# A depthwise convolution accumulated in PSUM, with two gate banks and 25 early taps, in a token mixer ahead of an expert stage

**Trace summary.** One profiled execution on the slowest core, in us unless ns is written; L12 is line 12 of the kernel. 1 busy time (PEld: TensorE's weight loads), 2 busy tenths in 40 slices (PEclk: granted clock), 3 DMA queues, 4 the chain that ended last, 5 costly groups with the idle time before them and its releaser, 6 DMA issues.

```text
span 586.4 us, 7835 instructions
## 1 busy us (share of the span) xinstructions
PE 519.3 (89%) x3030; PEld 378.2 (65%) x3030; DVE 278.9 (48%) x462; ACT 168.0 (29%) x267; POOL 189.1 (32%) x104
## 2 busy tenths in 40 slices
PE   6999996499849999999988999999898979999752
PEld 3799986499839999999975553535262525363231
DVE  3999999958993644442177120202020200201066
ACT  5524453323214534435341220202020201111024
POOL 2766794515544667655402001000000010001002
PEclk8899998789978999999998999999899988999886
DMA  8894444222430534545449497999999999999932
GB/s 262 229 336 141 161 139 130 91 90 91 145 125 1 161 123 166 171 133 191 200 166 421 194 426 318 423 421 421 420 420 421 423 419 421 421 401 383 350 81 89
DMA packets 55832, 148.41 MB, mean 253 GB/s; under 512 B 5430, under 2 KB 39941, under 8 KB 43488
## 3 DMA queue, kind: packets, MB, share of 16 engines
q1 hardware_dynamic: 53463, 145.54, 65.8%
q0 software_dynamic: 2016, 2.41, 1.1%
q10 hardware_dynamic: 320, 0.01, 0.0%
HBM read 141.16 MB, written 12.10 MB: 261 GB/s over the span
## 4 chain that ended last, share of the span: by engine, by line
PE 60%; DVE 20%; issue 11%; DMA 5%; ACT 2%; DVEq 1%; SPq 1%; POOLq 0%
PE bank L831 18%; PE bank L864 8%; PE bank L808 6%; PE bank L598 6%; PE bank L600 6%; PE bank L599 6%; DVE cacc L1340 5%; DMA wgu<-choice_rows 2%; DVE merged L1369 2%; PE bank L734 2%; PE bank L735 2%; PE bank L736 2%; DMA x_tok<-in_x_sample 1%; DMA choice_rows<-y_out,slot_row 1%; DVE invc L1264 1%
## 5 line engine op out<-in xcount | busy, mean ns | idle before, releaser
L484 POOL TENSOR_TENSOR wl<-raw,wh 128x1024 fp32r<-128x1024 f32 (+1 forms) x56 | 158.4, 2851 | 121.9 <-ACT wh L992 111.1
L831 PE MATMUL bank<-wgu,xgT 128*64 128x512 f32 x512 | 119.3, 621 | 13.4 <-issue 13.4
L598 PE MATMUL bank<-xh,wh 128*128 128x320 f32 x384 | 122.7, 319 | 1.3 <-POOL wl L484 1.3
L599 PE MATMUL bank<-xl,wh 128*128 128x320 f32 x384 | 119.9, 312 | 0.0
L600 PE MATMUL bank<-xh,wl 128*128 128x320 f32 x384 | 119.7, 312 | 0.0
L831 PEld LDWEIGHTS bank<-wgu,xgT 128*64 128x64 f32 x512 | 39.0, 143 | 87.1 <-issue 86.3
L532 POOL DMA_INDIRECT choice_rows<-y_out,slot_row x14 | 15.0, 1072 | 214.9 <-DVE y_out L1628 165.2
L598 PEld LDWEIGHTS bank<-xh,wh 128*128 128x128 f32 x384 | 73.6, 192 | 2.8 <-POOL wl L484 1.6
L599 PEld LDWEIGHTS bank<-xl,wh 128*128 128x128 f32 x384 | 73.6, 192 | 0.9 <-issue 0.6
L600 PEld LDWEIGHTS bank<-xh,wl 128*128 128x128 f32 x384 | 73.5, 191 | 0.0
L1340 DVE SCALAR_TENSOR_TENSOR cacc<-cext,prm,cacc 128x256 f32<-128x256 f32 x120 | 71.6, 670 | 0.0
(11 more groups left out here) (239 smaller groups left out, 644.4 us busy)
## 6 DMA issues: line engine op xcount, KB each, us to landing
wgu<-in_w_gate SPq DMA_DIRECT2D x32, 1024.0 KB, 12.7
wgu<-in_w_up SPq DMA_DIRECT2D x32, 1024.0 KB, 14.9
wd<-in_w_down SPq DMA_DIRECT2D x32, 1024.0 KB, 16.8
raw<-in_w_in SPq DMA_DIRECT2D x23, 1024.0 KB, 5.2
raw<-in_w_branch SPq DMA_DIRECT2D x16, 256.0 KB, 5.5
raw<-in_w_out SPq DMA_DIRECT2D x4, 1024.0 KB, 5.0
choice_rows<-zero_rows SPq DMA_DIRECT2D x10, 256.0 KB, 6.6
wgu<-choice_rows SPq DMA_DIRECT2D x4, 512.0 KB, 8.6
```

Source lines behind the costliest of these rows:

```text
L484: g.tensor_tensor(wl[q][:, rows, :], raw[q][:, rows, :], wh[q][:, rows, :].bitcast(F32), ALU.subtract).then_inc(sem("lo_done"), 1)
L598: mm(out, w_h, mh(m0 + k), start=(k == 0), stop=False)
L599: mm(out, w_h, ml(m0 + k), start=False, stop=False)
L831: last = mm(psG[s][q:q + 64, :].rearrange("p (w f) -> p w f", w=2), xgT[:, k, (2 * s + j) * CAP:(2 * s + j + 1) * CAP], wgu[s][j][:, :, k, ...
```

**Timings so far.**

- median of three runs: 589.75 us
- the profiled execution: 588.13 us, span 586.4 us
- PE busy: 519.3 us, 89%
- DVE busy: 278.9 us, 48%
- POOL busy: 189.1 us, 32%
- taps on the chain that ended last (L1340): 5.4% of the span
- DMA rate from 360 to 480 us: 420 to 421 GB/s
- mean granted TensorE clock: 0.941

**Task.**

```python
proj = xn @ w_in                      # 1024 -> 2048 for the branches, 4 x 1024 for the gates
# A: trailing means over 2/4/8/16 positions, divided by min(pos + 1, w), minus the token
br_a = pool_map((window_sum / cnt) - a_pool) * pool_scale
# B: GLU, causal depthwise conv of width 31, LayerNorm over channels, swish
glu = g_lin * sigmoid(g_gate)
cb = causal_dwconv(concat(conv_prev, glu), conf_dw) + conf_dw_b
br_b = silu(layernorm(cb))
# C: b_gate * conv3(c_gate * h_in)      D: u * chunk_spatial_mix(layernorm(v))
merged = sum_i sigmoid(gate_i) * (br_i @ w_branch[i])
h = x + merged @ w_out
# then RMSNorm, a router (group of 4, two of its 8 experts), SwiGLU experts, final RMSNorm
```

**Modification.** The accumulator of the wide convolution moves from the SBUF tile `cacc` to two PSUM banks (4 and 5); only the last tap writes `cacc`. The gate products use two banks instead of four, the branch products move to banks 2 and 3, and the output projection and the row transposes use other banks. 25 taps instead of 17 stand ahead of the first merge, so the loop there runs 24 taps instead of 16, six follow in the first branch and none in the second. The pooling means are formed by fused operations but for the first 16 positions, and the GLU product goes straight into the convolution's input, with one separate product for the last 96 tokens.

```diff
-TAPS_EARLY = 17
+TAPS_EARLY = 25
...
-    invc = pa("invc", [P, CT, NPR])
+    invc = pa("invc", [P, CT, HP + 1])
...
-    NORM_BANK = (banks[0], banks[1], banks[2], banks[6], banks[0], banks[1])
+    NORM_BANK = (banks[4], banks[5], banks[6], banks[3], banks[4], banks[5])
+    OUT_BANK = (banks[4:7], banks[0:3])
+    conv_ps = banks[4:6]
...
-            if isinstance(i, int) and g < 4:
+            if isinstance(i, int) and g < 2:
                 pe.wait_ge(sem("pj_ev"), 13 + g)
             else:
-                pe.wait_ge(sem("gate_sg"), g - 3)
-            split_product(banks[j % 4][:, 0:T], q, 0, KT, cols,
+                pe.wait_ge(sem("gate_sg"), g - 1)
+            split_product(banks[j % 2][:, 0:T], q, 0, KT, cols,
...
-            if not (isinstance(i, int) and g < 2):
+            if isinstance(i, int) and g < 2:
+                pe.wait_ge(sem("pj_ev"), 15 + g)
+            else:
                 pe.wait_ge(sem("gp_done"), g - 1)
-            out = banks[4 + j % 2][:, 0:T]
+            out = banks[2 + j % 2][:, 0:T]
...
+        early = HP + 1
         for n, (w, sums) in enumerate(zip(WINDOWS, (sum2[:, 0, :], sum4[:, 0, :], sum8, sum16))):
             q, ct = slice(64 * (n % 2), 64 * (n % 2) + 64), n // 2
-            v.tensor_tensor(vn[q, ct, 0:NPR], sums[q, HP:LP], invc[q, ct, :], ALU.mult)
-            last = v.tensor_scalar(smp(vn[q, ct:ct + 1, :])[:, 0], sums[q, LP:].rearrange("p (b s) -> p b s", b=NB)[:, :, HP:],
-                                   1.0 / w, None, ALU.mult)
+            v.scalar_tensor_tensor(vn[q, ct, early:NPR], sums[q, HP + early:LP], 1.0 / w, proj[q, ct, early:NPR],
+                                   ALU.mult, ALU.subtract)
+            v.scalar_tensor_tensor(smp(vn[q, ct:ct + 1, :])[:, 0],
+                                   sums[q, LP:].rearrange("p (b s) -> p b s", b=NB)[:, :, HP:], 1.0 / w,
+                                   smp(proj[q, ct:ct + 1, :])[:, 0], ALU.mult, ALU.subtract)
+            last = v.tensor_tensor(vn[q, ct, 0:early], sums[q, HP:HP + early], invc[q, ct, :], ALU.mult)
...
-        own.step(v.tensor_tensor(proj[:, 2:4, :], proj[:, 2:4, :], proj[:, 4:6, :], ALU.mult))
+        v.tensor_tensor(cext[:, :, HC:LC], proj[:, 2:4, 0:NPR], proj[:, 4:6, 0:NPR], ALU.mult)
+        own.step(v.tensor_tensor(seg(cext, LC, HC)[:, :, :, HC:], smp(proj[:, 2:4, :]), smp(proj[:, 4:6, :]), ALU.mult))
         own.last()
-        v.tensor_copy(cext[:, :, HC:LC], proj[:, 2:4, 0:NPR])
-        own.step(v.tensor_copy(seg(cext, LC, HC)[:, :, :, HC:], smp(proj[:, 2:4, :])))
-        own.last()
+        v.tensor_tensor(proj[:, 2:4, T - TAIL:T], proj[:, 2:4, T - TAIL:T], proj[:, 4:6, T - TAIL:T], ALU.mult).then_inc(sem("glu_tail"), 1)
...
+        def conv_view(ct, part):
+
+            if part == 0:
+                return conv_ps[ct][:, 0:NPR]
+            return conv_ps[ct][:, NPR:T].rearrange("p (b s) -> p b s", b=NB)
...
-                acc = acc_view(cacc, ct, part)
-                v.scalar_tensor_tensor(acc, tap_view(cext, LC, HC, ct, part, k), prm[:, ct, bass.ds(k, 1)], acc,
+                acc = conv_view(ct, part)
+                out = acc_view(cacc, ct, part) if isinstance(k, int) and k == CW - 1 else acc
+                v.scalar_tensor_tensor(out, tap_view(cext, LC, HC, ct, part, k), prm[:, ct, bass.ds(k, 1)], acc,
                                        ALU.mult, ALU.add).then_inc(conv, 1)
```

More of the change, by code:

```diff
@@ L467, in _ @@
         g.memset(before[:, :], 1.0).then_inc(const, 1)
-        g.iota(invc[:, :, :], pattern=[[0, CT], [1, NPR]], base=1, channel_multiplier=0,
+        g.iota(invc[:, :, :], pattern=[[0, CT], [1, HP + 1]], base=1, channel_multiplier=0,
                allow_small_or_imprecise_dtypes=True)
@@ L679, in tails @@
             pe.wait_ge(sem("z_done"), 1)
+            pe.wait_ge(sem("glu_tail"), 1)
             pe.wait_ge(sem("ln_cent"), 2)
@@ L724, in out_tile @@
             t0, n = TILES[t]
-            out = banks[3 * q + t][0:n, 0:CH]
+            out = OUT_BANK[q][t][0:n, 0:CH]
+            if c == 0 and t == 2:
+                pe.wait_ge(sem("tail_done"), 2)
             if c >= 2:
@@ L770, in _ @@
         pe.wait_ge(sem("wo_add"), NT * (N_OUT - 1))
-        pe.wait_ge(sem("tail_done"), 2)
         norm_rows(0)
@@ L778, in _ @@
         logits(2)
-        keep_clock(6, banks[5])
+        keep_clock(6, banks[2])
         pe.wait_ge(sem("both_done"), 1)
@@ L789, in _ @@
         last.then_inc(sem("cum_mm"), 1)
-        keep_clock(1, banks[5])
+        keep_clock(1, banks[2])
         def rows_in(i):
@@ L1035, in gate @@
                 act.wait_ge(sem("gp_done"), g - 1)
-            f(sig[j % 2][:, :], banks[j % 4][:, 0:T], ACT.Sigmoid).then_inc(sem("gate_sg"), 1)
+            f(sig[j % 2][:, :], banks[j % 2][:, 0:T], ACT.Sigmoid).then_inc(sem("gate_sg"), 1)
         def next_hi(i, j, kn=KT + CT):
@@ L1300, in _ @@
         own.last()
+        early = HP + 1
         for n, (w, sums) in enumerate(zip(WINDOWS, (sum2[:, 0, :], sum4[:, 0, :], sum8, sum16))):
             q, ct = slice(64 * (n % 2), 64 * (n % 2) + 64), n // 2
-            v.tensor_tensor(vn[q, ct, 0:NPR], sums[q, HP:LP], invc[q, ct, :], ALU.mult)
-            last = v.tensor_scalar(smp(vn[q, ct:ct + 1, :])[:, 0], sums[q, LP:].rearrange("p (b s) -> p b s", b=NB)[:, :, HP:],
-                                   1.0 / w, None, ALU.mult)
+            v.scalar_tensor_tensor(vn[q, ct, early:NPR], sums[q, HP + early:LP], 1.0 / w, proj[q, ct, early:NPR],
[4 more added lines that the diff above has]
+            last = v.tensor_tensor(vn[q, ct, 0:early], sums[q, HP:HP + early], invc[q, ct, :], ALU.mult)
         own.step(last)
         own.last()
-        v.tensor_tensor(vn[:, :, :], vn[:, :, :], proj[:, 0:2, :], ALU.subtract).then_inc(sem("pool_ready"), 1)
+        v.tensor_tensor(vn[:, :, 0:early], vn[:, :, 0:early], proj[:, 0:2, 0:early], ALU.subtract).then_inc(sem("pool_ready"), 1)
         dve.wait_ge(sem("pj_ev"), 6)
         dve.wait_ge(sem("prep_done"), 2)
-        own.step(v.tensor_tensor(proj[:, 2:4, :], proj[:, 2:4, :], proj[:, 4:6, :], ALU.mult))
+        v.tensor_tensor(cext[:, :, HC:LC], proj[:, 2:4, 0:NPR], proj[:, 4:6, 0:NPR], ALU.mult)
+        own.step(v.tensor_tensor(seg(cext, LC, HC)[:, :, :, HC:], smp(proj[:, 2:4, :]), smp(proj[:, 4:6, :]), ALU.mult))
         own.last()
-        v.tensor_copy(cext[:, :, HC:LC], proj[:, 2:4, 0:NPR])
-        own.step(v.tensor_copy(seg(cext, LC, HC)[:, :, :, HC:], smp(proj[:, 2:4, :])))
-        own.last()
+        v.tensor_tensor(proj[:, 2:4, T - TAIL:T], proj[:, 2:4, T - TAIL:T], proj[:, 4:6, T - TAIL:T], ALU.mult).then_inc(sem("glu_tail"), 1)
         conv_parts = [(ct, part) for ct in range(CT) for part in range(2)]
@@ L1327, in acc_view @@
             return acc[:, ct, 0:NPR] if part == 0 else smp(acc[:, :, :])[:, ct]
+        def conv_view(ct, part):
+            if part == 0:
+                return conv_ps[ct][:, 0:NPR]
+            return conv_ps[ct][:, NPR:T].rearrange("p (b s) -> p b s", b=NB)
         conv = sem("conv_step")
         for ct, part in conv_parts:
-            v.tensor_scalar(acc_view(cacc, ct, part), tap_view(cext, LC, HC, ct, part, 0),
+            v.tensor_scalar(conv_view(ct, part), tap_view(cext, LC, HC, ct, part, 0),
                             prm[:, ct, PRM["dw"]:PRM["dw"] + 1], prm[:, ct, PRM["dwb"]:PRM["dwb"] + 1],
@@ L1364, in merge @@
                 dve.wait_ge(sem("mg_add"), g - 1)
-            v.tensor_tensor(prod[j % 2][:, :], sig[j % 2][:, :], banks[4 + j % 2][:, 0:T], ALU.mult).then_inc(sem("gp_done"), 1)
+            v.tensor_tensor(prod[j % 2][:, :], sig[j % 2][:, :], banks[2 + j % 2][:, 0:T], ALU.mult).then_inc(sem("gp_done"), 1)
             dve.wait_ge(sem("gp_done"), g + 1)
@@ L1492, in _ @@
                 xc = x_tok[0:n, t, c * CH:(c + 1) * CH]
-                v.tensor_tensor(xc, xc, banks[3 * (c % 2) + t][0:n, 0:CH], ALU.add).then_inc(sem("wo_add"), 1)
+                v.tensor_tensor(xc, xc, OUT_BANK[c % 2][t][0:n, 0:CH], ALU.add).then_inc(sem("wo_add"), 1)
                 if c == N_OUT - 1:
```

**Effect.** The edit saved 3.7% of the run time.

The changed kernel took 566.17 us, the median of four runs (563.37 to 567.72), against 587.71 us (585.55 to 590.06) for the kernel before: a ratio of 0.9627, 95% interval 0.9564 to 0.969. It is 21.5 us faster. The profiled execution of the kernel after took 563.37 us; its span is 561.6 us, 24.8 us under that of before. It was the fastest of the four, so the spans differ by more than the medians.

What follows compares the result with a forecast made beforehand. VectorE, held up by GpSimd, was taken to set the mixer's pace from 82 to 193 us. The sum was 589.75 - 8 (centring) - 16 (second branch) + 1 (new waits) = 567 us, 80% range 560 to 577.

Steps and rivals of the forecast that it cites:

- What bounds the mixer: Mixer, 82 to 193 us: VectorE, not TensorE, sets the pace, held up by GpSimd when both VectorE operands lie in SBUF.
- The early loop and the centring: Before the first merge: 24 taps need 30 to 34 us, so the centring starts at 88 instead of 95.9, 8 us gained.
- Most of TensorE's wait behind the normalised v: Between the merges: short convolution and normalisation stay, and so does most of TensorE's wait behind them; no size given.
- The second branch: From near 141 to near 193 us: 52 us fall to 36, 16 us gained, as no taps are left there.
- The 36 us: Second branch: the time that eight gate tiles of 4.4 us each and the means need at full rate.
- 8 + 16: The two gains in us: 8 from the earlier centring, 16 from the second branch without taps.
- The 1 us taken off for new waits: Whole kernel: about 1 us of the gain is lost to new small waits.
- Two gate banks: Gate products: two banks suffice, since the branch product already waits for the merge two tiles earlier.
- Nothing is given back: After the mixer: expert loads start after it and move forward with it, so the gain is kept whole.
- a starting point of 589.75 us: The time of the kernel before, from which the forecast took off its gains.
- The way to slower: Early loop: PSUM taps still take 2.7 us, 24 end near 117 us, 595 us; chance of over 1% slower 0.03.
- The cause in the operands: Early taps and merges: GpSimd and VectorE collide when both VectorE operands lie in SBUF; a PSUM accumulator escapes.

**Why the prediction was right.**

**The main cause.** The gain comes from the accumulator's move to PSUM, because a tap with its accumulator there is not held up by GpSimd's weight subtraction. With the whole change in place but the accumulator back in SBUF, the kernel took 585.07 us; with it in PSUM, 566.17 us. With the accumulator in PSUM and only 17 early taps it took 567.88 us, so nearly all of the gain is there without the eight extra early taps. With the accumulator in SBUF and GpSimd's subtraction cut to a sixteenth of its columns in the kernel before, 16 taps fell from 43.58 to 21.49 us. PSUM is not simply faster: with the accumulator in SBUF and 25 early taps, the taps that came after GpSimd's last subtraction took 1.18 us each, as in PSUM (1.17 us).

**What bounds the mixer.** The forecast said that VectorE, held up by GpSimd, sets the pace from 82 to 193 us. It read this from 64-column taps that averaged more than 256-column ones (775 against 564 ns), and from a merge product with a PSUM operand that stayed at 480 ns beside an all-SBUF sum at 990 ns. This held: with the accumulator in PSUM the two kinds of tap take 282 and 482 ns, and the merge sum, left in SBUF, still takes 991 ns. The Trainium skill says on the page "SBUF — State Buffer", section "Who interferes with whom", that a VectorE instruction with two SBUF inputs contends with a GpSimd instruction that reads SBUF, and that one with at most one SBUF input, outside VectorE's two-port modes, does not. By that rule the move to PSUM frees the taps, and the trace agrees: 2.72 us a tap before, 1.17 us after.

**The early loop and the centring.** The forecast gave 30 to 34 us for 24 taps and a gain of 8 us, as the centring would wait for TensorE's mean instead. The loop took 28.09 us, less than the range, which changed nothing, as VectorE then waited 9.10 us for the mean. The centring came 10.9 us earlier, at 84.98 instead of 95.89 us. The term was 2.9 us too small because it left TensorE's mean where it was, near 88 us, while that mean came 3.5 us earlier as well (83.70 against 87.25 us). About half of that is not of the PSUM move: with the accumulator in SBUF and 17 early taps the mean came at 85.42 us. Of the rest, 1.1 us is a wait of TensorE for GpSimd's low part, which that run has and the changed kernel does not. Most of TensorE's wait behind the normalised v was forecast to stay; it is 8.1 us before and after.

**The second branch.** The forecast took it from 52 to 36 us, 16 off. Between the last merge products of the two branches it was 51.2 us and is now 37.4 us, 13.8 off. Before, TensorE stood idle for 10.8 us of it: 7.7 us for the finished convolution, and 3.1 us for two merge products that stood behind taps. The other 3.0 us are the clock, which the forecast did not name: for practically the same matmuls TensorE was busy for 40.4 us at a mean granted clock of 0.90 before, and for 37.4 us at 1.00 now. The 36 us left too little for the channel means: eight tiles of 4.4 us and two groups of four matmuls that take 1.1 us each are 37.4 us.

The reason given, that no taps are left in this branch, is only a part of it. With the accumulator in PSUM and 17 early taps, which leaves the later taps in the branch, it took 41.2 us: 10.0 of the 13.8 us come from faster taps, 3.8 us from moving eight of them ahead. With the accumulator in SBUF, moving them ahead also gave 37.4 us, but the first branch paid for it.

So 8 + 16 was 10.6 + 13.8 (first branch's end, second branch's length): each term was off by 2 to 3 us, in opposite directions, and it is luck that the sum of 24 us was met by the 24.4 us at the output projection. The 1 us taken off for new waits was not seen in this trace.

**Two gate banks.** They were forecast to suffice, and they do: no wait for a gate bank is among TensorE's waits, and from 141 us to the end of the last branch TensorE is busy throughout.

**Nothing is given back.** The weights of the experts were forecast to move forward with the mixer. They do: the first is issued at 247.50 instead of 271.87 us, and the stage from the output projection to the end stays at 320.5 us (320.9 before). By medians the gain is 21.5 us, 3.3 us less than the 24.8 us between the two profiled spans, of which the one after was the fastest run; the forecast of 567 us lies 0.8 us from the median. It took 22.75 us off a starting point of 589.75 us, the median of three runs; with the fourth that median is 587.71 us, so the starting point was 2.0 us too high and the gain 1.2 us too large, and these errors offset each other too.

**The way to slower.** It was put at 595 us: 24 taps at 2.7 us each, should PSUM not help. This step was wrong. With the accumulator in SBUF and 25 early taps the kernel took 585.07 us. The price of 2.7 us was one for taps beside a busy GpSimd. When TensorE stops behind the merges, GpSimd soon has nothing to subtract, and the remaining taps run free: the last subtraction ended at 89.6 us, the taps behind it took 1.18 us each, and all 24 took 53.16 us, 2.2 us each, and not 65.

**The cause in the operands.** The forecast put it too narrowly, as "both VectorE operands lie in SBUF". Operations with a single SBUF tensor as input that write SBUF are held as well. In the changed kernel four TENSOR_SCALAR operations of the short convolution took 6.39 us (4.20 us before). With GpSimd's work cut, the same four took 1.01 us in the kernel before.

**What to carry to other kernels.**

When small VectorE operations take as long as large ones, look at what GpSimd does in the same stretch before changing the shapes or the order; an accumulator that is read and written many times is the first thing to think of for PSUM. Count the banks that this needs against the waits that already stand behind them: here two of four gate banks could be given up without a wait. A delay that comes from a neighbour's work is no fixed price per operation, because it ends when the neighbour runs dry; moving the held operations to another place in the order (17 to 25 early taps in SBUF) then changes little.

**What the runs showed of the hardware.**

The delay did not depend on the size of the held operation. VectorE clamps the pooling divisors in four TENSOR_SCALAR operations in place; the change cut them from 256 to 16 columns. The timelines of the kernel before and of the kernel after:

```profile
17.62 7.47 DVE L1264 TENSOR_SCALAR invc<-invc 64x256 f32<-64x256 f32 x4
```

```profile
17.35 7.26 DVE L1270 TENSOR_SCALAR invc<-invc 64x16 f32<-64x16 f32 x4
```

A sixteenth of the columns saved 0.21 us, while the same 256-column operations took 1.23 us when GpSimd's subtraction was cut. In both kernels GpSimd was in a run of four subtractions from about 14 to 24 us. The reciprocal behind them, which took 3.35 us with and without GpSimd's full work, fell to 0.35 us with the columns. The Trainium skill, page "SBUF — State Buffer", section "Who interferes with whom", counts `tensor_scalar` among the operations that can enter a two-port mode and then contend with GpSimd, and says that the loser is blocked for the whole instruction. These rows agree.

Not every GpSimd instruction does it. Here are GpSimd's timeline of the kernel before, and a stretch of the chain of work that ended last in the same trace (start us, us, what; L1340 is a tap; the MEMSET row names no input tile, so it only writes):

```profile
68.83 5.71 POOL L484 TENSOR_TENSOR wl<-raw,wh 128x1024 fp32r<-128x1024 f32 x2 [1.69 <-ACT wh L992]
74.48 2.23 POOL L498 MEMSET merged<- 128x2560 f32 x1
```

```profile
72.72 1.82 issue
74.55 0.17 DVE cacc L1340
...
74.94 0.37 DVE cacc L1340 x2
...
75.54 0.36 DVE cacc L1340 x2
...
78.76 1.79 issue
```

The chain has gaps of 1.8 us between taps while GpSimd subtracts, and none longer than 0.2 us between 74.55 us and 78.5 us, through all of the memset.

The collision costs GpSimd something too: with the taps in PSUM the median of its subtractions fell from 2560 to 2408 ns.

What is left of the collision is large. The one run of the kernel before with GpSimd's work cut is 15.9 us faster than the changed kernel's median, and 13.0 us by the profiled spans. Of the 13.0 us, 3.3 us are gained up to the centring and 9.7 us from there to the end of the first branch; the second takes the same 37.3 us. In the first branch TensorE then waits for nothing, where the changed kernel still waits 8.1 us for the normalised v. Two groups of operations on the way to it are still held: the four of the short convolution (6.39 us against 1.01 us) and the two that scale v (3.78 us against 0.80 us). How much of this could be had with the full computation was not tried.
